# A hybrid encoder layer on 8 cores: the last chunk but one multiplied in plain fp32, the last half chunk split by tiles, the last column block summed and stored in two halves

### What does this kernel compute?

```python
# S = 512 tokens, D = 2048, FFN_DIM = 5632
h  = rmsnorm(x, norm1_g)
u  = h @ w_in                                     # 2048 x 5120
a  = conformer_conv_group(u[..., :2048], ...)     # GLU, 31-tap conv, LayerNorm, swish
b  = dilated_attention_group(u[..., 2048:], ...)
x  = x + concat([a, b]) @ w_out                   # 2048 x 2048
h2 = rmsnorm(x, norm2_g)
t  = depthwise_conv_seq(h2 @ w_up, ffn_dw_w, ffn_dw_b)      # 2048 x 11264
x  = x + (silu(t[..., :FFN_DIM]) * t[..., FFN_DIM:]) @ w_down   # 5632 x 2048
```

### What does the change do?

The chunk `("down", 10, 10, 2)`, the last but one of the kernel, becomes plain: its tiles are multiplied as raw fp32 by the unsplit hidden values `gated` (64 rows), into rows 0 to 63 of its bank. The last unit is split tile by tile, with a semaphore for its first tile, so that TensorE can begin on the first tile. The last column block is copied, summed, added and stored in two halves of 256 columns; the sum of its second half goes to a bank of `turn`.

```diff
--- before.py
+++ after.py
@@ -170,7 +170,7 @@
 
 def is_plain(chunk):
 
-    return chunk[0] in ("value", "gate") and chunk[1] == 1 or chunk[0] == "v"
+    return chunk[0] in ("value", "gate") and chunk[1] == 1 or chunk[0] == "v" or chunk == ("down", GROUPS - 1, GROUPS - 1, OUT_COLS - 2)
 
 
 def tokens_read(chunks, kg):
@@ -396,6 +396,7 @@
                              "hid_high_ready", "hid_low_ready"))
         down_ready, down_summed, out_ready, out_written = (sem(n) for n in (
             "down_ready", "down_summed", "out_ready", "out_written"))
+        last_high_ready, last_low_ready = sem("last_high_ready"), sem("last_low_ready")
 
         def unit_after(stage, i):
 
@@ -437,6 +438,17 @@
 
         DOWN_END = [2 * (down_end(GROUPS - 2) + n + 1) for n in range(OUT_COLS - 1)]
 
+        LAST_COLS = [slice(NCOL * n, NCOL * (n + 1)) for n in range(OUT_COLS - 1)]
+        LAST_COLS += [slice(at, at + NCOL // 2) for at in (D - NCOL, D - NCOL // 2)]
+
+        def sum_bank(made):
+
+            return (turn, turn, side, side, turn)[made][:, made % 2, :]
+
+        def in_bank(cols):
+
+            return slice(cols.start % NCOL, cols.start % NCOL + cols.stop - cols.start)
+
         def late_split(u):
 
             return plan[u // 2][0] == "rows" and u % 2 == 1
@@ -556,11 +568,10 @@
 
                     sp.wait_ge(w_low_ready, splits_before[2 * spare + 1] + 1)
                     sp.dma_start(res[0:QROWS, :], x_rows).then_inc(res_in, 16)
-            for n in range(OUT_COLS):
+            for n, cols in enumerate(LAST_COLS):
                 sp.wait_ge(out_ready, n + 1)
-                sp.dma_start(out[:, NCOL * n:NCOL * (n + 1)], res[1:1 + ROWS, NCOL * n:NCOL * (n + 1)]
-                             ).then_inc(out_written, 16)
-            sp.wait_ge(out_written, 16 * OUT_COLS)
+                sp.dma_start(out[:, cols], res[1:1 + ROWS, cols]).then_inc(out_written, 16)
+            sp.wait_ge(out_written, 16 * len(LAST_COLS))
 
         @block.scalar
         def _(act):
@@ -593,6 +604,11 @@
                                         raw(c)[:, HALF * half + NCOL * j:HALF * half + NCOL * (j + 1)], ACT.Copy,
                                         scale=token_scale(KC // 2 * half + j))
                     last.then_inc(w_high_ready, 1)
+                elif u == UNITS - 1:
+                    for j in range(KC // 2):
+                        at = slice(NCOL * j, NCOL * (j + 1))
+                        activate(w_high[:, n % SPLITS, at], raw(c)[:, HALF + NCOL * j:HALF + NCOL * (j + 1)], ACT.Copy
+                                 ).then_inc(w_high_ready if j else last_high_ready, 1)
                 else:
                     activate(w_high[:, n % SPLITS, :], raw(c)[:, HALF * half:HALF * (half + 1)], ACT.Copy
                              ).then_inc(w_high_ready, 1)
@@ -705,7 +721,10 @@
                 act.wait_ge(unit_done, 2 * (down_end(GROUPS - 2) + n + 1))
                 if n >= 2:
                     act.wait_ge(down_summed, n - 1)
-                activate(down_rows[:, n % 2, :], acc[:, n, :], ACT.Copy).then_inc(down_ready, 1)
+                for cols in LAST_COLS:
+                    if cols.start // NCOL == n:
+                        activate(down_rows[:, n % 2, in_bank(cols)], acc[:, n, in_bank(cols)], ACT.Copy
+                                 ).then_inc(down_ready, 1)
 
 
             act.wait_ge(zeros_ready, 1)
@@ -868,6 +887,14 @@
                 if u >= UNITS or plain[u // 2]:
                     return
                 half, n = u % 2, splits_before[u]
+                if u == UNITS - 1:
+                    for j in range(KC // 2):
+                        dve.wait_ge(*((w_high_ready, n + 1) if j else (last_high_ready, 1)))
+                        at = slice(NCOL * j, NCOL * (j + 1))
+                        v.tensor_tensor(w_low[:, n % SPLITS, at], raw(u // 2)[:, HALF + NCOL * j:HALF + NCOL * (j + 1)],
+                                        w_high[:, n % SPLITS, at].bitcast(F32), ALU.subtract
+                                        ).then_inc(w_low_ready if j else last_low_ready, 1)
+                    return
                 dve.wait_ge(w_high_ready, n + 1)
                 if plan[u // 2][0] == "rows":
                     for j in range(KC // 2):
@@ -1174,12 +1201,11 @@
                         dve.wait_ge(hid_high_ready, g + 1)
                         v.tensor_tensor(hid[:, g % 2, :, ROWS:2 * ROWS], flat_tiles(gated[:]),
                                         hid[:, g % 2, :, 0:ROWS].bitcast(F32), ALU.subtract).then_inc(hid_low_ready, 1)
-            for n in range(OUT_COLS):
-
-                dve.wait_ge(down_summed, n + 1)
-                cols = slice(NCOL * n, NCOL * (n + 1))
-                v.tensor_tensor(res[0:QROWS, cols], res[0:QROWS, cols], turn[0:QROWS, n % 2, :] if n < 2 else
-                                side[0:QROWS, n % 2, :], ALU.add).then_inc(out_ready, 1)
+            for made, cols in enumerate(LAST_COLS):
+
+                dve.wait_ge(down_summed, made + 1)
+                v.tensor_tensor(res[0:QROWS, cols], res[0:QROWS, cols], sum_bank(made)[0:QROWS, in_bank(cols)], ALU.add
+                                ).then_inc(out_ready, 1)
 
         @block.tensor
         def _(pe):
@@ -1203,14 +1229,17 @@
 
             def down_sum(n):
 
-                pe.wait_ge(down_ready, n + 1)
                 if n < 2:
                     pe.wait_ge(up_tap, KC * (2 * GROUPS - 1 + n))
                 else:
                     pe.wait_ge(up_ready, 2 * GROUPS - 3 + n)
-                dst = turn[0:QROWS, n % 2, :] if n < 2 else side[0:QROWS, n % 2, :]
-                mm(dst, con[:, K_SUM:K_SUM + QROWS], down_rows[:, n % 2, :], start=True, stop=True
-                   ).then_inc(down_summed, 1)
+                for made, cols in enumerate(LAST_COLS):
+                    if cols.start // NCOL == n:
+                        pe.wait_ge(down_ready, made + 1)
+                        if made == OUT_COLS:
+                            pe.wait_ge(out_ready, 1)
+                        mm(sum_bank(made)[0:QROWS, in_bank(cols)], con[:, K_SUM:K_SUM + QROWS],
+                           down_rows[:, n % 2, in_bank(cols)], start=True, stop=True).then_inc(down_summed, 1)
 
             def side_work(u):
                 if u == K_OUT[0]:
@@ -1332,6 +1361,8 @@
 
                 if plain[u // 2]:
                     pe.wait_ge(w_arrived[slots[u // 2][0]], 16 * slots[u // 2][1])
+                elif u == UNITS - 1:
+                    pe.wait_ge(last_low_ready, 1)
                 else:
                     pe.wait_ge(w_low_ready, splits_before[u | 1 if stage == "rows" else u] + 1)
                 if stage == "k" and i == 0:
@@ -1430,11 +1461,20 @@
                     if i == 0 and half == 0:
                         pe.wait_ge(x2_ready, n + 1)
 
+                    if plain[u // 2]:
+                        pe.wait_ge(hidden_ready, i + 1)
                     for j in range(KC // 2):
+                        if plain[u // 2]:
+                            done = mm(acc[0:ROWS, n, :], gated[:, ROWS * (half + j):ROWS * (half + j + 1)],
+                                      raw(u // 2)[:, NCOL * (half + j):NCOL * (half + j + 1)], start=False,
+                                      stop=half + j == KC - 1, skip_group_check=True)
+                            continue
+                        if u == UNITS - 1 and j:
+                            pe.wait_ge(w_low_ready, splits_before[u] + 1)
                         for w in (w_high, w_low):
                             done = mm(acc[:, n, :], hid[:, i % 2, half + j, :], w[:, splits_before[u] % SPLITS, NCOL * j:NCOL * (j + 1)],
                                       start=i == 0 and half + j == 0 and w is w_high,
-                                      stop=i == GROUPS - 1 and half + j == KC - 1 and w is w_low)
+                                      stop=i == GROUPS - 1 - (n == OUT_COLS - 2) and half + j == KC - 1 and w is w_low)
                 done.then_inc(unit_done, 1)
                 if u - 2 in DOWN_END:
                     down_sum(DOWN_END.index(u - 2))
```

### What does the profiler show before the change?

How to read it: one execution, slowest core, us unless ns; L and a number is a source line. 1 busy time by engine, 2 the same in 40 slices (tenths; PEclk the granted TensorE clock), 3 DMA queues, 4 the chain that set the end, 5 groups by cost and what they waited for, 6 DMA issues and landing times.

```text
span 681.8 us, 8564 instructions; the slowest of 8 cores (676.2 to 681.8 us)
## 1 busy us (share of the span) xinstructions
PE 645.1 (95%) x3046; PEld 430.1 (63%) x3046; DVE 556.5 (82%) x826; ACT 543.2 (80%) x891; POOL 0.2 (0%) x4
## 2 busy tenths in 40 slices
PE   7999999999998999999989999999999988889877
PEld 4877768774497996555556666666665545445544
DVE  3786964586789428899889999999998879888987
ACT  4786564686899767789989999999998778789875
POOL 0000000000000000000000000000000000000000
PEclk8999999999999999999989999999999999999999
DMA  8958573199999999999999999999999999999992
GB/s 224 323 198 287 197 246 124 63 296 341 344 339 343 333 332 331 331 346 347 343 347 318 343 336 344 339 343 328 348 341 336 347 326 346 344 341 336 327 336 94
DMA packets 30103, 208.10 MB, mean 305 GB/s; under 512 B 3499, under 2 KB 3627, under 8 KB 5675
## 3 DMA queue, kind: packets, MB, share of 16 engines
q1 hardware_dynamic: 30061, 207.56, 90.0%
HBM read 207.02 MB, written 0.52 MB: 304 GB/s over the span
## 4 chain that ended last, share of the span: by engine, by line
PE 42%; DMA 26%; DVE 19%; ACT 10%; issue 3%; SPq 0%; ACTq 0%
DMA w_raw<-w_up_dram 20%; DVE w_low L881 14%; PE acc L1192 6%; PE acc L1193 6%; PE acc L1194 6%; ACT w_high L570 5%; DMA w_raw<-w_down_dram 5%; PE acc L1352 4%; PE side L1192 3%; PE side L1194 3%; PE side L1193 3%; PE side L1403 3%; ACT tap_products L570 2%; PE acc L1435 2%; DVE up_conv L1033 1%
## 5 line engine op out<-in xcount | busy, mean ns | idle before, releaser
L881 DVE TENSOR_TENSOR w_low<-w_raw,w_high 128x1024 fp32r<-128x1024 f32 x344 | 404.6, 1221 | 67.7 <-ACT w_high L570 65.6
L570 ACT ACTIVATE w_high<-w_raw 128x1024 fp32r<-128x1024 f32 x344 | 352.0, 1061 | 76.8 <-PE acc L1194 30.9
L1192 PE MATMUL side<-w_high,h_high 128*66 128x512 f32 (+1 forms) x416 | 166.2, 400 | 8.6 <-DVE w_low L881 8.3
L1193 PE MATMUL side<-w_low,h_high 128*66 128x512 f32 (+1 forms) x416 | 164.0, 394 | 0.0
L1194 PE MATMUL side<-w_high,h_low 128*66 128x512 f32 (+1 forms) x416 | 163.7, 393 | 0.0
L1192 PEld LDWEIGHTS side<-w_high,h_high 128*66 128x66 f32 (+1 forms) x416 | 57.7, 139 | 54.4 <-DVE w_low L881 21.3
L1435 PE MATMUL acc<-w_high,hidden_parts 128*128 128x512 f32 x176 | 74.7, 425 | 11.3 <-DVE w_low L881 11.1
L1194 PEld LDWEIGHTS side<-w_high,h_low 128*66 128x66 f32 (+1 forms) x416 | 57.7, 139 | 38.9 <-issue 0.4
L1193 PEld LDWEIGHTS side<-w_low,h_high 128*66 128x66 f32 (+1 forms) x416 | 57.8, 139 | 33.9 <-issue 0.4
L1435 PE MATMUL acc<-w_low,hidden_parts 128*128 128x512 f32 x176 | 69.9, 397 | 0.0
L1192 PE MATMUL acc<-w_high,h_high 128*128 128x512 f32 x128 | 51.0, 399 | 3.0 <-DVE w_low L881 3.0
(11 more groups left out here) (148 smaller groups left out, 683.7 us busy)
## 6 DMA issues: line engine op xcount, KB each, us to landing
w_raw<-w_up_dram SPq DMA_DIRECT2D x88, 1024.0 KB, 30.5
w_raw<-w_down_dram SPq DMA_DIRECT2D x43, 1024.0 KB, 33.1
w_raw<-w_in_dram SPq DMA_DIRECT2D x39, 1024.0 KB, 12.8
w_raw<-w_out_dram SPq DMA_DIRECT2D x16, 1024.0 KB, 27.9
x_raw<-x_t_dram SPq DMA_DIRECT2D x8, 512.0 KB, 16.6
w_raw<-x_tok_dram SPq DMA_DIRECT2D x4, 1024.0 KB, 27.4
w_raw<-w_in_dram SPq DMA_DIRECT2D x2, 512.0 KB, 8.7
w_raw<-w_down_dram SPq DMA_DIRECT2D x2, 512.0 KB, 28.8
```

The source lines that it names most:

```text
L570: return nc.scalar.activation(*args, **kwargs)
L881: v.tensor_tensor(w_low[:, n % SPLITS, :], raw(u // 2)[:, HALF * half:HALF * (half + 1)], w_high[:, n % SPLITS, :].bitcast(F32), ALU.subtr ...
L1192: mm(bank, high(j), wh, start=first and j == 0, stop=False)
L1193: mm(bank, high(j), wl, start=False, stop=False)
```

### How fast was the old version?

| | |
|---|---|
| time, median of 3 runs | 683.16 us (683.13 to 684.43) |
| profiled execution: its time | 683.59 us |
| profiled execution: span of the slowest core (7) | 681.8 us (the others 676.2 to 680.1) |
| mean granted TensorE clock, core 7 | 0.995 |
| busy: TensorE, VectorE, ScalarE | 645.1, 556.5, 543.2 us |
| DMA read over the span | 207.02 MB, 304 GB/s |
| busy in 670 to 682 us: TensorE, VectorE, ScalarE | 8.35, 7.08, 4.69 us |
| DMA share of 16 engines in 660 to 670 us, in 670 to 682 us | 0.72, 0.16 |

### What was predicted before the run?

Weight transfers were taken to pace the kernel until 668.60 us, then TensorE in the last 11 us. Terms: +1.58 - 0.1 - 0.27 - 0.1 = +1.1 us, giving 684.3 us, range 682.9 to 685.2 us.

### What happened to the run time?

Run time stayed within half a per cent, up by 0.31%.

| | before | after |
|---|---|---|
| time, median | 684.39 us | 686.41 us |
| ratio after / before | | 1.0031, 95% interval 1.0020 to 1.0043 |
| profiled execution: its time | 683.59 us | 685.85 us |
| span of the slowest core | 681.8 us (core 7) | 684.0 us (core 2; the others 678.5 to 683.8) |

The kernel became slower by 0.31%, 2.1 us of 684.4. Forecast was 684.3 us, +1.1 us, in a range of 682.9 to 685.2 us. The forecast started from 683.16 us, the median of 3 runs. In this comparison the kernel before took 684.39 us, 1.2 us more, so the 2.1 us between 684.3 and 686.41 us are 1.2 us of that start and 0.9 us of the change itself.

What follows compares the result with a forecast made beforehand.

Steps and rivals of the forecast that it cites:

- The price of one plain matmul: In the last 11 us on TensorE: 0.86 us per plain fp32 matmul, 3.44 us for four, against 1.86 us for eight split ones.
- TensorE's added time: At F, on a busy TensorE: four plain fp32 matmuls replace eight packed split matmuls, +1.58 us.
- a wait that goes away: At F's first unit: a split unit behind a wait shows 1.20 us, a packed one 0.93, so 0.27 us goes.
- the halved last block: At the end on VectorE: third addition and two halves take about 1.55 us in all against 1.58 before.
- smaller last store: At the kernel's end, after the last addition: a smaller last store may give 0.1 us.
- tile-wise split: At the last half chunk: TensorE comes to it later, with both splits ready, so nothing is gained.
- earlier start of F: On TensorE ahead of F: one low split leaves the chain, so F starts about 0.1 us earlier.
- The way to the other side: Slowest core's last transfers land some 2 us later: F's missing split leaves the path, about 681.7 us; chance of faster 0.15.

### Why the prediction named the right cause and was still too low

- **The main cause.** Call E the last chunk but two, F the last but one (the one made plain) and G the last. F in plain fp32 keeps TensorE longer on the path that sets the end than its split did. From F's first matmul to the end of the unit behind it, with one sum between, it is 5.84 us on TensorE, and was 3.92 us. With F split again and all else as changed the kernel took 0.9986 of the time of before (0.9972 to 1.0000). With F alone plain the stretch from the first copy of E, which starts when E has landed, to the end went from 16.12 to 17.58 us in the mean of the cores, against 17.76 with the whole change. The forecast had this cause and this direction, but called a change within 0.2% the likeliest, +1.1 us; measured were +0.31%, 2.1 us.

- **The time and the range.** The forecast of 684.3 us, with a range of 682.9 to 685.2 us, stood on 683.16 us for the kernel before, from three runs. Beside the changed kernel the unchanged one took 684.39 us. Of the 2.1 us by which 686.41 us lies above the forecast, 1.2 us are this difference, which no term of the forecast could hold; the other 0.9 us are in the two steps below that failed.

- **The price of one plain matmul: right.** It was taken as 0.86 us from an earlier stage, 3.44 us for four, against 1.86 us for the eight split ones. With the four back to back they took 3.58 us. This agrees with the Trainium skill, "FP8 and Floating Point Precision", section "TensorE Precision Notes", by which a true fp32 matmul makes four passes through the array: the traces have 0.86 us beside 0.23 us for one fp32r matmul of 512 columns, 3.7 times as much. The split form needs two matmuls for each tile here, because the high and low rows of the hidden values stand side by side in one stationary operand: two fp32r matmuls (0.46 us) against one fp32 of 0.86.

- **What failed first: the borders of the plain matmuls were left out.** The forecast put TensorE's added time at 1.58 us (3.44 - 1.86), less 0.27 us for a wait that goes away, 1.31 us; it measured 1.92 us. It took each plain matmul at the rate of a long row. In the kernel after, the two plain units take 1.86 us each where two matmuls cost 1.72, the sum between them 1.00 instead of 0.86, and the unit behind them 1.12 instead of 0.93: 0.6 us in all. Placing the sum of column block 0 ahead of the four plain matmuls, and not between them, removed two of the four borders and 0.28 us. The timeline shows the weight loads at these borders starting only when TensorE is through with the matmul before:

```profile
672.73 0.19 PEld L1241 LDWEIGHTS turn<-down_rows,constants 128*66 128x66 f32 x2 [0.81 <-issue]
672.73 1.07 PE L1241 MATMUL turn<-down_rows,constants 128*66 128x512 f32 x2
673.73 0.19 PEld L1468 LDWEIGHTS acc<-w_raw,gated 128*64 128x64 f32 x2 [0.81 <-issue]
673.74 1.93 PE L1468 MATMUL acc<-w_raw,gated 128*64 128x512 f32 x4
674.22 0.14 PEld L1468 LDWEIGHTS acc<-w_raw,gated 128*64 128x64 f32 x1 [0.29 <-issue]
```

  The load and the matmul start together at 672.73, and 0.01 us apart at 673.73, after 0.81 us without a load; within the plain units the load starts after 0.29 us, while a matmul still runs, and is hidden.

  A border of plain fp32 does not cost this everywhere. In the earlier stage of the kernel before, whose rows gave the price, the next load is hidden at the end of a plain unit, before an fp32 matmul with 128 columns of weights:

```profile
158.09 1.88 PE L1352 MATMUL acc<-w_raw,h_plain 128*96 128x512 f32 x4
...
159.38 0.14 PEld L1292 LDWEIGHTS turn<-constants,k_rows 128*128 128x128 f32 x1 [0.27 <-issue]
...
159.81 1.04 PE L1292 MATMUL turn<-constants,k_rows 128*128 128x128 f32 x8
```

  The next matmul starts 1.72 us after the unit did, twice 0.86, so nothing was lost. There the stationary operand of the plain matmuls has 96 columns; F's has 64 (`128*64`), beside 66 in the sum and 128 in the split units. Every border of F is a change between 64 columns and more. Where the width changes otherwise and no wait for data comes between (96 to 128 or 66 columns between 158 and 182 us, 66 to 128 columns behind the sum of block 0 in the kernel before), the traces show the load hidden and at most 0.02 us lost. So the cost may belong to the width of 64 and not to plain fp32; no run gave F a wider operand, and this stays open.

- **What failed second: the halved last block.** The forecast had the halved block and its smaller last store give 0.1 us. The additions did end 0.24 us earlier, counted from the end of TensorE's last unit, but from the last addition to the end it takes 3.19 us instead of 2.68. The issues of the stores stand in a row on one queue: the store of block 2 starts at 680.17 us, the two halves behind it, 0.59 us each, and the last half waits about 0.55 us for its turn, though its addition is done. Issued from ScalarE the last store started at once, but landed 2.5 us after its issue in the mean of the cores and not 2.2, and the path was 0.25 us shorter. The Trainium skill, "DMA: Bandwidth & Descriptors", section "Issuing engines are not separate DMA queues", says that transfers started from several engines share the same 16 DMA engines, and that only the issuing time is saved; the traces agree in that the wait went and the landing did not get shorter; it got 0.3 us longer. In all the halves and the tile-wise split cost 0.2 us instead of saving 0.1: by so much the path with the whole change (17.76 us) is longer than with F alone plain (17.58 us).

- **The sum again.** From the slowest core before to the slowest core after, counted from the first copy of E: 0.1 us earlier start of F, -0.11 measured; matmuls of F and their surroundings +1.92 instead of 1.58 - 0.27 = 1.31; additions and last store -0.24 + 0.55 = +0.31 instead of -0.1. Together +2.1 us instead of +1.1.

- **The tile-wise split: right, it does nothing.** TensorE reaches the last unit at 677.6 us in the kernel after; its high parts are made by 672.3 and its low parts by 673.4 us. Split by tiles or in one piece, the last unit takes 0.92 us on TensorE.

- **The way to the other side: it did not happen, but half of it is there.** The forecast named a landing of the last chunks 2 us later against the matmuls as the case in which the missing split pays, and put it at 681.7 us. The space between the landings of the chunks does matter: before, the end hung on the plain chunk's own landing and came 13.2 us after its first copy, wherever that lay; now it comes about 17.7 us after the chunk ahead landed. The first copies of the two chunks lay 2.4 to 3.4 us apart, and by an estimate from these figures the change would be even at 17.7 - 13.2 = 4.5 us apart, and the loss is 2.1 us on a core with 2.4 us and 1.1 us on one with 3.4. A landing 2 us later on the slowest core (4.4 us apart) would by this have been about even and not 1.5 us faster; no run had it.

- **A lower clock as a rival cause.** In all nine executions of the kernel after in the comparison that gave 1.0031 two or more cores show a mean granted clock of 0.96 or less. In the profiled one these are cores 2 and 3, the two slowest: between 270 and 420 us they had 0.82 of the full clock in the mean, which lies between its two levels, 2.4 and 1.2 GHz. The windows of core 2, of the kernel after, and of core 7, of the kernel before (us, busy of PE, PEld, DVE, ACT, POOL, PE clock, DMA share, GB/s):

```profile
270.00:420.00 150.00, 149.14 (x601) 93.07 (x600) 131.60 (x164) 126.64 (x190) 0.00 (x0) 0.82 1.00 338
```

```profile
270.00:420.00 150.00, 145.90 (x653) 89.98 (x652) 140.49 (x177) 136.07 (x207) 0.00 (x0) 0.99 0.99 337
```

  TensorE did 601 matmuls there and not 653, but the transfers went on at the same rate, and E was first copied at 666.24 us on core 2 and at 666.18 us on the slowest core before. On another chip, where no core had a lower clock in the executions taken, the mean core still lost 1.35 us. So the clock is not the main cause. But it may have a share in the 2.1 us. In the same execution the six cores at full clock copied E first at 660.9 to 665.2 us. Over eight of the nine executions (without one of 716 us) the 38 spans of cores with a lower clock average 682.6 us and the 26 at full clock 681.4 us, with an error of 0.6 us on the difference. And without a lower clock the slowest core lost 1.35 us, with an error of 0.6 us. How much the clock adds is open.

### What carries over to other kernels?

Price a switch from a split to a plain fp32 matmul on the engine that ends last at that place: here it took 2.3 us of ScalarE and VectorE work off a path where only their first 0.1 us counted, and put 1.9 us on TensorE, which had no idle time left. Take the price of a matmul from rows with the same stationary operand and the same neighbours: at each border of the 64-column plain matmuls 0.14 to 0.2 us came on top here, at those of the 96-column ones at most 0.02 us. Where a border costs, keep the plain matmuls in one run. Take the time before again beside the changed kernel: it moved by 1.2 us here, as much as the forecast change. Before the last store is cut in pieces, look at how long one issue holds its queue: at 0.6 us each, a piece that is ready 0.34 us after the one before only joins the row.

### What did the runs show that was not expected?

- Weight loads at the borders of the plain fp32 units with a 64-column stationary operand were not hidden behind the matmul before (0.81 us without a load, then load and matmul at once); between the 66-column fp32 sum and a 128-column fp32r unit, and behind the 96-column plain units of the earlier stage, they were.
- A 64 KB store of 64 rows is hardly quicker than one of 128 KB: in the kernel after it landed 2.1 to 2.4 us after its issue on the eight cores, the larger ones 2.2 to 2.4 us. The last three issues took 0.59 us each in the mean; in the kernel before the median issue took 0.51 us.
- A 64 KB store issued from ScalarE landed later after its issue than one issued from SyncE in the same execution, on all eight cores, 2.5 against 2.3 us in the mean.
- The end was a fixed time behind one landing on all eight cores, 13.2 us behind the plain chunk's before and 17.6 to 17.8 us behind the one ahead of it after, on seven of eight. The path from a landing to the end can so be compared to 0.1 us, where the times of whole runs scatter by more than 1 us.
